# The residual rows' scale and bias after each norm move from VectorE to GpSimd, ahead of GpSimd's row loads

## The chip, the cores and the metric

One Trainium2 chip, all 8 cores running the same program on their own rows with shared weights; no core waits for another. The metric is device time in microseconds (us) of the slowest core.

## What is computed

One step of a two-layer decoder. Each layer is three sub-layers, so there are six (n = 0 to 5): 0, 2, 3 and 5 are gated feed-forward blocks (SwiGLU, 1024 to 2816 and back), 1 (`EVEN`) is attention with retention heads, 4 (`ODD`) a gated short convolution. Around every sub-layer stands the same code (fp32 throughout):

```python
sh, sc, g = mods[:, :, 3*n], mods[:, :, 3*n+1], mods[:, :, 3*n+2]       # rows that depend on the conditioning vector
f = sublayer(x * (1.0 + sc) + sh)
x = layernorm(ALPHA * x + g * f, ln_g[n], ln_b[n])                       # ... * g + b ; 0.5 * g in feed-forward blocks
```

## The kernel before

Sub-layer 0 and the projections of sub-layer 1 run on all 512 positions. From the output projection of sub-layer 1 on ("the last part", from about 745 us of the profiled span), each core keeps only its own `ROWS` = 68 rows, so every tile of the residual stream `own_x` is 68 partitions by 1024 columns, and time goes by weights. Each weight matrix is a stream of 1 MB chunks (128 x 2048 fp32, `raw`), loaded by SP's queue into 11 slots. A chunk is then cut in two: ScalarE writes the high part (`w_hi`, L1090), VectorE subtracts it (`w_lo <- raw, w_hi`, L1320), and TensorE multiplies with three products per tile (`parts`, L690). VectorE and ScalarE cut two chunks ahead of TensorE (`lead`), in three buffer sets. SP may load into a slot once VectorE has cut the chunk that was in it (`lo_dve`).

Every engine's order is written out by hand, and engines wait for each other through semaphores.

`norm(n)` on VectorE (L1684 on) ends sub-layer n. It adds the gated output to `own_x`, takes mean and variance, makes the next sub-layer's input `h_row` from two premixed rows (m_sc, m_sh), cuts one weight chunk, makes `h_lo`, and only then finishes `own_x` itself: subtract mean and multiply by 1/deviation (L1715), multiply by `m_lng` (L1716), add `m_lnb` (L1717). L1717 raises `mods_free`. VectorE waits for that count itself and goes on with the next sub-layer's cuts.

GpSimd has almost nothing to do in this part: for n = 2 to 5 it waits for `mods_free` and then issues eight loads of rows for the next sub-layer: m_gate in two pieces (L658, L659), m_lng and m_lnb (L670), and, while another sub-layer follows, m_sc and m_sh in two pieces each (L658, L659). For n = 5 there are only the first four. These tiles are single: they may be overwritten only after the norm before has read them.

`prepare(n, step)` on VectorE premixes the loaded rows in four steps. Step 0 waits for all eight loads (`mods_in`), and in a feed-forward block halves m_gate (L1674). It stands in group 4 of 11 of a feed-forward block and in group 2 of 6 of the convolution (n = 4), after that group's two cuts. In a feed-forward group, VectorE's work is: two cuts, `hid_lo` of the group before (L1731), `prepare` in groups 4 to 7, and `gated` (L1745), which TensorE transposes (L1036) after the first product of the next group.

In the text below, A, B and C are the three cuts that follow a norm on VectorE (the chunks of groups 1 and 2 of the next sub-layer), and "the norm of n" is `norm(n)`; its row loads serve sub-layer n + 1.

Of the kernel before, what the change touches and what calls it, by code (L numbers as in the profile page):

```python
# [25 lines left out]
MIX = NH * HD  # L26
# [11 lines left out]
ROWS = PR + SLOTS  # L38
# [7 lines left out]
NSUB = 6  # L46
EVEN, ODD = 1, 4
# [208 lines left out]
def build_step(nc, a, out):  # L256
# [7 lines left out]
    with ExitStack() as ctx:  # L264
# [197 lines left out]
        def _(sp):  # L462
# [106 lines left out]
                    w_refill(AT["out", 0, g, 0])  # L569

            sp.wait_ge(ev("drained"), TT * len(ROUNDS))
            sp.dma_start(mask[:, :], a["t_mask"]).then_inc(ev("mask_in"), 16)
            for g in range(len(EVEN_GROUPS)):
                for q in range(2):
                    w_refill(AT["in", EVEN, g, q])
# [26 lines left out]
            while next_w[0] < NW:  # L602
# [1 line left out]
                    sp.wait_ge(ev("cu_made"), 2)  # L604
                    sp.dma_start(out["u"], cu[:, :]).then_inc(ev("stored"), 16)
                load_chunk()
            sp.wait_ge(ev("y_made"), 1)
            sp.dma_start(out["y"], x[0:ROWS, 0, :]).then_inc(ev("stored"), 16)
            sp.wait_ge(ev("stored"), 16 * 4)

# [1 line left out]
        @block.gpsimd  # L612
        def _(pool):
            def gather(table, into, s, done):

                pool.indirect_dma_start(out=into, out_offset=None, in_=table,
                                        in_offset=bass.IndirectOffsetOnAxis(ap=page_rows[:, s:s + 1], axis=0)).then_inc(ev(done), 16)

            pool.memset(cond_act[:, :, :], 0.0).then_inc(ev("cond_blank"), 1)

            for j in range(2, TT):
                pool.wait_ge(ev(f"x_in{j}"), 16)
                pool.wait_ge(ev("first_p_made"), 2)
                pool.tensor_tensor(h_rows[0][j][:, :], x[:, j, :], first_mods["f_scp"][:, :], ALU.mult).then_inc(ev("scaled"), 1)
            e_lng, e_lnb, e_sc0, e_sh0, e_scp, e_shp = next_mods.values()
            for j in range(TT):
                pool.wait_ge(ev("normed"), j + 1)
                if j >= 2:
                    pool.wait_ge(*late("turned", EVEN, 2 * (j - 1)))
                for half in range(2):  # L630
                    w = slice(half * 512, half * 512 + 512)
                    row = h_rows[EVEN][j % 2][:, w]
                    pool.tensor_tensor(row, x[:, j, w], (e_scp if j else e_sc0)[:, w], ALU.mult).then_inc(ev("scaled"), 1)  # L633
                    pool.wait_ge(ev("scaled"), TT - 2 + 2 * j + half + 1)
                    pool.tensor_tensor(row, row, (e_shp if j else e_sh0)[:, w], ALU.add).then_inc(ev("h_row"), 1)

            pool.wait_ge(ev("ada_used"), 2 * NADA)
            pool.memset(p_pad[:, :, :, :], 0.0).then_inc(ev("p_blank"), 1)
            pool.wait_ge(ev("rows_known"), 1)
            for s in range(SLOTS):  # L640
                gather(a["cache_logf"], lf_past[:, s, :, :].rearrange("p g h -> p (g h)"), s, "lf_in")
            pool.wait_ge(ev("w_used"), FREE_FROM)
            pool.wait_ge(ev("fg_made"), 1)
            for s in range(SLOTS):
                gather(a["cache_k"], pages[:, s, :, :].rearrange("p g c -> p (g c)"), s, f"k_in{s}")

            pool.wait_ge(ev("kr_copied"), TT)
            for j in range(TT):
                pool.tensor_tensor(by_head(kr_tok[:, j, :]), by_head(kr_tok[:, j, :]),
                                   tail[:, j, :].unsqueeze(2).to_broadcast([128, NH, HD]), ALU.mult).then_inc(ev("tail_made"), 1)  # L650
            for s in range(SLOTS):
                pool.wait_ge(ev("k_read"), RUN // 2 * (s + 1))
                gather(a["cache_v"], pages[:, s, :, :].rearrange("p g c -> p (g c)"), s, f"v_in{s}")

            def load_rows(tile, v):

                w = slice(v * D, (v + 1) * D)
                pool.dma_start(tile[0:PR, :], mods[0, w].partition_broadcast(PR)).then_inc(ev("mods_in"), 16)  # L658
                pool.dma_start(tile[PR:ROWS, :], mods[1:3, w]).then_inc(ev("mods_in"), 16)  # L659

            def load_next(n):

                load_rows(m_sc, 3 * n + 4)
                load_rows(m_sh, 3 * n + 3)

            def load_norm(n):

                load_rows(m_gate, 3 * n + 2)
                for tile, name in ((m_lng, "ln_g"), (m_lnb, "ln_b")):
                    pool.dma_start(tile[0:ROWS, :], a[name][n].partition_broadcast(ROWS)).then_inc(ev("mods_in"), 16)  # L670


            pool.wait_ge(ev("scored"), NH)
            load_next(EVEN)
            pool.wait_ge(ev("ret_state_made"), 2)
            load_norm(EVEN)
            for n in range(EVEN + 1, NSUB):
                pool.wait_ge(ev("mods_free"), n - EVEN)
                load_norm(n)
                if n + 1 < NSUB:  # L680
                    load_next(n)
# [3 lines left out]
        def _(pe):  # L685
# [293 lines left out]
                mm = pe.matmul(ps[0:ROWS, 3, :], to_slot[:, s, :], own_out[:, s, :], start=s == 0, stop=s == SLOTS - 1)  # L979
            mm.then_inc(ev("slots_placed"), 1)  # L980
            pe.wait_ge(ev("ret_state_made"), 2)
            for half, ready in ((1, "ret_cat_made"), (0, "fox_cat_made")):
                pe.wait_ge(ev(ready), 1)
                for t in range(4):
                    mm = pe.transpose(turned_bank(half)[:, t, :], cat[:, half * 512 + t * 128:half * 512 + (t + 1) * 128], ident[0:ROWS, 0:ROWS])
                mm.then_inc(ev("cat_turned"), 1)
# [324 lines left out]
        def _(dve):  # L1311
# [266 lines left out]
                dve.tensor_scalar(s_past[:, s, :, RUN], ps[:, 7, s * NH:(s + 1) * NH], cst("only_first"), None, ALU.add  # L1578
                                  ).then_inc(ev("s_new_read"), 1)

            dve.wait_ge(ev("mask_in"), 16)
            dve.wait_ge(ev("q_wide_made"), SLOTS)

            def masked_scores(h):
# [71 lines left out]
            chain(dve.reciprocal(head_dev[:, :], head_dev[:, :]))  # L1656
            chain(dve.tensor_tensor(by_head(o_ret[:, :]), by_head(centred[:, :]), per_head(head_dev), ALU.mult))
            dve.wait_ge(ev("gr_made"), 1)
            dve.tensor_tensor(cat[:, MIX:], o_ret[:, :], gate_r[:, :], ALU.mult).then_inc(ev("ret_cat_made"), 1)
            dve.wait_ge(ev("slots_placed"), 1)  # L1660
            dve.tensor_tensor(cat[:, 0:MIX], cat[:, 0:MIX], ps[0:ROWS, 3, :], ALU.add).then_inc(ev("fox_cat_made"), 1)
            for k, half in enumerate((1, 0)):
                dve.wait_ge(ev("cat_hi"), k + 1)
                tiles = slice(4 * half, 4 * half + 4)
# [19 lines left out]
            def norm(n):  # L1684

                last = AT["out", n, (FG if n in FFN else 4) - 1, 0]
                for half in range(2):
                    w = slice(half * 512, half * 512 + 512)
                    dve.wait_ge(*((ev("w_used"), last + 1) if half else (ev("half_out"), n)))
                    chain(dve.tensor_tensor(y_weighted[:, w], ps[0:ROWS, 4 + half, :], m_gate[0:ROWS, w], ALU.mult))  # L1690
                    chain(dve.scalar_tensor_tensor(own_x[:, w], own_x[:, w], ALPHA, y_weighted[:, w], ALU.mult, ALU.add))  # L1691
                    link(dve.bn_stats(stats[0:ROWS, half, :], own_x[:, w]))
                u = mean_of(ROWS)
                if n + 1 < NSUB:

                    halves = [slice(half * 512, half * 512 + 512) for half in range(2)]
                    scaled = lambda w: link(dve.scalar_tensor_tensor(h_row[:, w], own_x[:, w], moments[0:ROWS, u, 0:1], own(m_sc)[:, w],
                                                                     ALU.subtract, ALU.mult))
                    scaled(halves[0])
                    invert(ROWS, u)  # L1700
                    for half, w in enumerate(halves):
                        if half:
                            scaled(w)
                            rest()
                        dve.scalar_tensor_tensor(h_row[:, w], h_row[:, w], rstd[0:ROWS, u:u + 1], own(m_sh)[:, w], ALU.mult, ALU.add
                                                 ).then_inc(ev("h_row"), 1)
                    cut_until(last + lead(last))
                    for half in range(2):
                        dve.wait_ge(*late("h_hi", n + 1, half + 1))
                        tiles = slice(4 * half, 4 * half + 4)  # L1710
                        dve.tensor_tensor(h_lo[:, tiles, :], turned_bank(6 + half), h_hi[:, tiles, :].bitcast(F32), ALU.subtract
                                          ).then_inc(ev("h_lo"), 1)
                else:
                    invert(ROWS, u)
                chain(dve.tensor_scalar(own_x, own_x, moments[0:ROWS, u, 0:1], rstd[0:ROWS, u:u + 1], ALU.subtract, ALU.mult))  # L1715
                chain(dve.tensor_tensor(own_x, own_x, own(m_lng), ALU.mult))  # L1716
                dve.tensor_tensor(own_x, own_x, own(m_lnb), ALU.add).then_inc(ev("mods_free" if n + 1 < NSUB else "y_made"), 1)  # L1717
                if n + 1 < NSUB:
                    dve.wait_ge(ev("mods_free"), n)

            for g in range(4):
                c = AT["out", EVEN, g, 0]
# [142 lines left out]
```

## Time and profile before

| | us |
|---|---|
| median of 3 runs | 1163.86 (1163.21 to 1254.44) |
| profiled execution | 1168.82 |
| span of its slowest core (core 6) | 1167.0 |
| spans of all cores | 1156.7 to 1167.0 |
| TensorE busy, slowest core | 1034.9 (89%) |
| VectorE busy | 728.7 (62%) |
| ScalarE busy | 430.7 (37%) |
| GpSimd busy | 61.9 (5%) |

Busy time is from the slowest core. A busy share is an average over the whole span; the stretch from 745 us on has other limits than the start. Start times in the rows below are us from the start of that core's span. In the profiled execution all cores show a mean granted TensorE clock of 0.921 to 0.927.

### The profile page before, as it was taken

Reading aid. Unit: us, or ns where it says so; the run is one execution under the profiler, and the core shown is the slowest. Engines: PE = TensorE matmul, PEld = TensorE weight load, DVE = VectorE, ACT = ScalarE, POOL = GpSimd, SP = SyncE. Lnnn points to the kernel's source line nnn. Section 1 sums busy time; section 2 is a strip of 40 time slices with the busy share of each in tenths; the row PEclk is TensorE's granted clock in tenths of the full one; section 3 lists DMA queues with packets and bytes.
Section 4 is the critical chain, followed back from the end, with each engine's and each line's share of the span. In section 5 each row is a group of like instructions: output and inputs, shape, how many; then the busy total and the mean of one; then the engine's idle time right before and its main releaser. Section 6 shows DMA issues by size and latency. Waiting matters only on the chain.

```text
span 1167.0 us, 11709 instructions; the slowest of 8 cores (1156.7 to 1167.0 us)
## 1 busy us (share of the span) xinstructions
PE 1034.9 (89%) x4721; PEld 673.7 (58%) x4721; DVE 728.7 (62%) x744; ACT 430.7 (37%) x409; POOL 61.9 (5%) x70
## 2 busy tenths in 40 slices
PE   5497999999999999958998789969989997767995
PEld 1264567866668766746785357635545564434663
DVE  0644355455553455575533575499989989589986
ACT  1212122112222122222324531347767775435773
POOL 0200000000000000027000201010001001000000
PEclk9889899999999999988999855789999998888998
DMA  7988786268883377641323815769999999967970
GB/s 230 327 308 243 257 295 257 108 229 287 294 289 139 131 290 294 168 164 44 108 109 138 294 38 190 227 233 348 337 341 313 358 343 333 329 233 231 342 282 10
DMA packets 42170, 276.98 MB, mean 237 GB/s; under 512 B 6440, under 2 KB 6824, under 8 KB 10884
## 3 DMA queue, kind: packets, MB, share of 16 engines
q1 hardware_dynamic: 38852, 261.37, 64.6%
q0 software_dynamic: 3264, 14.86, 4.1%
q8 instruction: 37, 0.61, 0.2%
q14 instruction: 17, 0.14, 0.1%
HBM read 274.76 MB, written 1.44 MB: 237 GB/s over the span
## 4 chain that ended last, share of the span: by engine, by line
PE 69%; DVE 16%; DMA 7%; ACT 4%; issue 2%; POOL 1%; SPq 1%; DVEq 0%; ACTq 0%
PE ps L690 55%; PE ps L711 6%; DVE w_lo L1320 6%; DMA ada_w<-w_ada 2%; ACT w_hi L1090 2%; DMA m_sh<-mods 2%; DMA e_lnb<-ln_b 1%; PE ps L924 1%; DMA const<-t_const 1%; PE ps L948 1%; POOL h_rows L633 1%; PE ps L735 1%; PE ps L952 1%; DMA out_k<-kf_own 1%; DVE x L1691 1%
## 5 line engine op out<-in xcount | busy, mean ns | idle before, releaser
L1320 DVE TENSOR_TENSOR w_lo<-raw,w_hi 128x2048 fp32r<-128x2048 f32 x166 | 379.1, 2290 | 284.7 <-ACT w_hi L1090 270.8
L1090 ACT ACTIVATE w_hi<-raw 128x2048 fp32r<-128x2048 f32 x166 | 317.3, 1913 | 331.3 <-PE ps L690 319.5
L690 PE MATMUL ps<-w_hi,h_hi 128*68 128x512 f32 (+1 forms) x416 | 167.0, 402 | 22.5 <-DVE w_lo L1320 19.0
L690 PE MATMUL ps<-w_hi,h_lo 128*68 128x512 f32 (+1 forms) x416 | 165.3, 397 | 0.0
L690 PE MATMUL ps<-w_lo,h_hi 128*68 128x512 f32 (+1 forms) x416 | 165.0, 397 | 0.0
L690 PE MATMUL ps<-h_hi,w_hi 128*128 128x512 f32 x384 | 159.1, 414 | 1.4 <-DVE h_lo L1359 1.4
L690 PE MATMUL ps<-h_lo,w_hi 128*128 128x512 f32 x384 | 151.4, 394 | 0.0
L690 PE MATMUL ps<-h_hi,w_lo 128*128 128x512 f32 x384 | 151.1, 393 | 0.0
L690 PEld LDWEIGHTS ps<-h_hi,w_hi 128*128 128x128 f32 x384 | 73.0, 190 | 69.5 <-issue 54.5
L690 PEld LDWEIGHTS ps<-w_hi,h_hi 128*68 128x68 f32 (+1 forms) x416 | 63.3, 152 | 57.9 <-DVE w_lo L1320 23.0
L711 PE MATMUL ps<-ada_w,cond_act 128*32 128x512 f32 x576 | 78.9, 623 | 10.2 <-DMA ada_w<-w_ada 10.2
L690 PEld LDWEIGHTS ps<-w_lo,h_hi 128*68 128x68 f32 (+1 forms) x416 | 63.0, 151 | 34.0 <-issue 1.0
L690 PEld LDWEIGHTS ps<-h_lo,w_hi 128*128 128x128 f32 x384 | 72.9, 190 | 16.6
L690 PEld LDWEIGHTS ps<-h_hi,w_lo 128*128 128x128 f32 x384 | 73.2, 191 | 13.3
L690 PEld LDWEIGHTS ps<-w_hi,h_lo 128*68 128x68 f32 (+1 forms) x416 | 63.3, 152 | 30.4 <-issue 1.0
L690 PE MATMUL ps<-w_hi,g_hi 128*128 128x512 f32 x176 | 68.6, 390 | 0.2
L690 PE MATMUL ps<-w_lo,g_hi 128*128 128x512 f32 x176 | 68.5, 389 | 0.0
L690 PE MATMUL ps<-w_hi,g_lo 128*128 128x512 f32 x176 | 68.5, 389 | 0.0
L690 PE MATMUL ps<-w_hi,hid_hi 128*68 128x512 f32 x148 | 59.9, 405 | 3.7 <-DVE w_lo L1320 3.7
L690 PE MATMUL ps<-w_hi,hid_lo 128*68 128x512 f32 x148 | 59.5, 402 | 0.0
L690 PE MATMUL ps<-w_lo,hid_hi 128*68 128x512 f32 x148 | 59.3, 401 | 0.0
L1131 ACT ACTIVATE silu_big<-ps 128x512 f32<-128x512 f32 x22 | 13.1, 598 | 97.7 <-PE ps L690 97.7
(278 smaller groups left out, 1028.3 us busy)
## 6 DMA issues: line engine op xcount, KB each, us to landing
raw<-w_all SPq DMA_DIRECT2D x166, 1024.0 KB, 12.6
ada_w<-w_ada SPq DMA_DIRECT2D x72, 1024.0 KB, 9.5
x<-x_in SPq DMA_DIRECT2D x4, 512.0 KB, 11.1
m_lng<-ln_g POOLq DMA_DIRECT2D x5, 272.0 KB, 6.7
m_lnb<-ln_b POOLq DMA_DIRECT2D x5, 272.0 KB, 9.5
m_gate<-mods POOLq DMA_DIRECT2D x5, 264.0 KB, 4.5
decay<-t_decay SPq DMA_DIRECT2D x1, 1088.0 KB, 10.4
m_sc<-mods POOLq DMA_DIRECT2D x4, 264.0 KB, 12.1
```

The lines of the kernel that those rows point to most:

```text
L633: pool.tensor_tensor(row, x[:, j, w], (e_scp if j else e_sc0)[:, w], ALU.mult).then_inc(ev("scaled"), 1)
L690: mm = pe.matmul(into, l, r, start=first and step == 0, stop=final and step == 2)
L711: mm = pe.matmul(into[32 * u:32 * u + 32, :], cond_act[:, i % 2 * 4 + u, :], ada_w[i % ADA_RING][:, u, :], start=i % 2 == 0 and (u > 0 or ...
L735: mm = pe.matmul(ps[:, 2 * (g % 2) + u, :], cst(sel), ada_sums[g % 2][:, :], start=True, stop=True)
L924: mm = pe.matmul(ps[:, 4 + h % 2, j * ROWS:(j + 1) * ROWS], kr_t[half_of(h), h // 2, j * 128:(j + 1) * 128], qr_t[half_of(h), h // 2, :], ...
L948: mm = pe.matmul(ps[0:ROWS, 6, columns], probs_t[h % 2][:, j, :], vf_tok[:, j, columns], start=j == 0, stop=j == TT - 1)
L952: pe.matmul(ps[0:ROWS, 7, columns], ret[h % 2][:, j, :], vr_tok[:, j, columns], start=j == 0, stop=False)
L1090: act.activation(w_hi[cut][:, :], raw[slot][:, :], ACT.Identity).then_inc(ev("hi_done"), 1)
L1131: act.activation(silu_big[:, u, :], ps[:, first_bank + 2 * u, :], ACT.Silu).then_inc(ev("silu"), 1)
L1320: dve.tensor_tensor(w_lo[cut][:, :], raw[slot][:, :], w_hi[cut][:, :].bitcast(F32), ALU.subtract).then_inc(ev("lo_dve"), 1)
L1691: chain(dve.scalar_tensor_tensor(own_x[:, w], own_x[:, w], ALPHA, y_weighted[:, w], ALU.mult, ALU.add))
```

## The change

After the norms of n = 1 to 4, VectorE only centres `own_x` (L1715) and raises `own_centred`. GpSimd waits for it, multiplies by m_lng, waits for its own multiplication, adds m_lnb, raises `mods_free`, and then issues the row loads as before. VectorE no longer waits for `mods_free` after the norm; it waits for it at the start of the next norm. The last norm (n = 5) stays on VectorE. Some semaphores are merged (mask_in into gates_in, the two cat events into one, y_made into mods_free), with the same order of waits.

```diff
             load_norm(EVEN)
+            own_rows = x[0:ROWS, 0, :]
             for n in range(EVEN + 1, NSUB):
+                pool.wait_ge(ev("own_centred"), n - EVEN)
+                pool.tensor_tensor(own_rows, own_rows, m_lng[0:ROWS, :], ALU.mult).then_inc(ev("own_scaled"), 1)
+                pool.wait_ge(ev("own_scaled"), n - EVEN)
+                pool.tensor_tensor(own_rows, own_rows, m_lnb[0:ROWS, :], ALU.add).then_inc(ev("mods_free"), 1)
                 pool.wait_ge(ev("mods_free"), n - EVEN)
                 load_norm(n)
...
             def norm(n):

                 last = AT["out", n, (FG if n in FFN else 4) - 1, 0]
+                if n > EVEN:
+                    dve.wait_ge(ev("mods_free"), n - EVEN)
...
-                chain(dve.tensor_scalar(own_x, own_x, moments[0:ROWS, u, 0:1], rstd[0:ROWS, u:u + 1], ALU.subtract, ALU.mult))
-                chain(dve.tensor_tensor(own_x, own_x, own(m_lng), ALU.mult))
-                dve.tensor_tensor(own_x, own_x, own(m_lnb), ALU.add).then_inc(ev("mods_free" if n + 1 < NSUB else "y_made"), 1)
+                centred_own = dve.tensor_scalar(own_x, own_x, moments[0:ROWS, u, 0:1], rstd[0:ROWS, u:u + 1], ALU.subtract, ALU.mult)
                 if n + 1 < NSUB:
-                    dve.wait_ge(ev("mods_free"), n)
+                    centred_own.then_inc(ev("own_centred"), 1)
+                else:
+                    chain(centred_own)
+                    chain(dve.tensor_tensor(own_x, own_x, own(m_lng), ALU.mult))
+                    dve.tensor_tensor(own_x, own_x, own(m_lnb), ALU.add).then_inc(ev("mods_free"), 1)
```

## Rows read from the trace of the kernel before

**Rows 1.** The page's busy time, share of the span and instructions, two engines.

```profile
PE 1034.9 (89%) x4721; PEld 673.7 (58%) x4721; DVE 728.7 (62%) x744; ACT 430.7 (37%) x409; POOL 61.9 (5%) x70
```

**Rows 2.** The chain that ended last, after the norm of n = 4: start, us, work.

```profile
1062.09 1.23 DVE x L1716
1063.34 1.23 DVE x L1717
1064.60 2.31 DVE w_lo L1320
1066.94 2.98 PE ps L690 x12
```

**Rows 3.** Timeline, TensorE's first product after cut A, n = 1, 2, 3.

```profile
780.59 0.45 PE L690 MATMUL ps<-w_hi,h_hi 128*68 128x512 f32 x1 [1.08 <-DVE w_lo L1320]
...
884.39 0.45 PE L690 MATMUL ps<-w_hi,h_hi 128*68 128x512 f32 x1
...
988.41 0.45 PE L690 MATMUL ps<-w_hi,h_hi 128*68 128x512 f32 x1 [0.97 <-DVE w_lo L1320]
```

**Rows 4.** Timeline of GpSimd, first and last row loads after the norms.

```profile
778.50 0.52 POOL L658 DMA_DIRECT2D m_gate<-mods  x1 [33.32 <-DVE x L1717]
...
782.09 0.51 POOL L659 DMA_DIRECT2D m_sh<-mods  x1
882.30 0.54 POOL L658 DMA_DIRECT2D m_gate<-mods  x1 [99.71 <-DVE x L1717]
...
886.05 0.51 POOL L659 DMA_DIRECT2D m_sh<-mods  x1
986.17 0.54 POOL L658 DMA_DIRECT2D m_gate<-mods  x1 [99.61 <-DVE x L1717]
```

**Rows 5.** DMA issues, last load landing (us from issue), after n = 1 and 2.

```profile
m_sh<-mods POOLq DMA_DIRECT2D x1, 8.0 KB, 13.6
...
m_sh<-mods POOLq DMA_DIRECT2D x1, 8.0 KB, 21.6
```

**Rows 6.** Timeline of VectorE where step 0 of `prepare` waits for loads.

```profile
805.07 0.68 DVE L1674 TENSOR_SCALAR m_gate<-m_gate 68x1024 f32<-68x1024 f32 x1
...
908.87 0.68 DVE L1674 TENSOR_SCALAR m_gate<-m_gate 68x1024 f32<-68x1024 f32 x1
...
1011.85 4.49 DVE L1320 TENSOR_TENSOR w_lo<-raw,w_hi 128x2048 fp32r<-128x2048 f32 x2 [10.56 <-DMA m_sh<-mods]
```

**Rows 7.** Timeline of TensorE: group 4's transposes, then matmuls after an idle stretch.

```profile
909.93 0.34 PE L1036 MATMUL ps<-const,gated 68*128 68x68 f32 x2
...
1014.20 0.69 PE L690 MATMUL ps<-w_hi,h_hi 128*68 128x512 f32 x1 [8.46 <-DVE w_lo L1320]
1014.69 0.63 PE L690 MATMUL ps<-w_hi,h_lo 128*68 128x512 f32 x1
...
1017.62 0.40 PE L690 MATMUL ps<-w_lo,h_hi 128*68 128x512 f32 x1
```

**Rows 8.** Timeline where GpSimd and VectorE both compute from SBUF.

```profile
41.76 6.29 POOL L624 TENSOR_TENSOR h_rows<-x,f_scp 128x1024 f32<-128x1024 f32 x2 [40.70 <-DMA x<-x_in]
42.49 3.36 DVE L1401 TENSOR_TENSOR h_rows<-x,f_scp 128x1024 f32<-128x1024 f32 x1
...
521.35 2.28 DVE L1320 TENSOR_TENSOR w_lo<-raw,w_hi 128x2048 fp32r<-128x2048 f32 x1
...
521.37 3.38 POOL L633 TENSOR_TENSOR h_rows<-x,e_sc 128x512 f32<-128x512 f32 x1
```

**Rows 9.** Lines L624 and L1320 by form: ns min/median/max.

```profile
L624 POOL TENSOR_TENSOR h_rows<-x,f_scp x2: 3006/3158/3310, 41.8 to 44.7; 128x1024 f32<-128x1024 f32 x2
...
L1320 DVE TENSOR_TENSOR w_lo<-raw,w_hi x166: 2279/2293/2295, 54.5 to 1148.3; 128x2048 fp32r<-128x2048 f32 x166
```

**Rows 10.** Busy time by stretch: PE PEld DVE ACT POOL, clock, DMA share, GB/s.

```profile
780.00:784.00 4.00, 3.41 (x16) 2.12 (x17) 4.00 (x4) 2.55 (x4) 2.60 (x6) 1.00 0.91 213
...
884.00:888.00 4.00, 3.86 (x19) 2.26 (x18) 3.83 (x4) 3.52 (x4) 2.56 (x5) 1.00 0.93 305
```

More of the change, by code:

```diff
@@ L571, in _ @@
             sp.wait_ge(ev("drained"), TT * len(ROUNDS))
-            sp.dma_start(mask[:, :], a["t_mask"]).then_inc(ev("mask_in"), 16)
+            sp.dma_start(mask[:, :], a["t_mask"]).then_inc(ev("gates_in"), 16)
             for g in range(len(EVEN_GROUPS)):
@@ L606, in _ @@
                 load_chunk()
-            sp.wait_ge(ev("y_made"), 1)
+            sp.wait_ge(ev("mods_free"), NSUB - EVEN)
             sp.dma_start(out["y"], x[0:ROWS, 0, :]).then_inc(ev("stored"), 16)
@@ L981, in _ @@
             pe.wait_ge(ev("ret_state_made"), 2)
-            for half, ready in ((1, "ret_cat_made"), (0, "fox_cat_made")):
-                pe.wait_ge(ev(ready), 1)
+            for k, half in enumerate((1, 0)):
+                pe.wait_ge(ev("cat_made"), k + 1)
                 for t in range(4):
@@ L1579, in _ @@
                                   ).then_inc(ev("s_new_read"), 1)
-            dve.wait_ge(ev("mask_in"), 16)
+            dve.wait_ge(ev("gates_in"), 16 * 5)
             dve.wait_ge(ev("q_wide_made"), SLOTS)
@@ L1658, in _ @@
             dve.wait_ge(ev("gr_made"), 1)
-            dve.tensor_tensor(cat[:, MIX:], o_ret[:, :], gate_r[:, :], ALU.mult).then_inc(ev("ret_cat_made"), 1)
+            dve.tensor_tensor(cat[:, MIX:], o_ret[:, :], gate_r[:, :], ALU.mult).then_inc(ev("cat_made"), 1)
             dve.wait_ge(ev("slots_placed"), 1)
-            dve.tensor_tensor(cat[:, 0:MIX], cat[:, 0:MIX], ps[0:ROWS, 3, :], ALU.add).then_inc(ev("fox_cat_made"), 1)
+            dve.tensor_tensor(cat[:, 0:MIX], cat[:, 0:MIX], ps[0:ROWS, 3, :], ALU.add).then_inc(ev("cat_made"), 1)
             for k, half in enumerate((1, 0)):
```

## The prediction

> **What bounds the kernel now.** I read the page first. TensorE is busy 89% of the span, VectorE 62%, GpSimd 5% [rows 1]. That makes VectorE look like an engine with room and GpSimd like a free one, but these are averages over the span; the change only touches the stretch from 775 us on, so that stretch decides. There VectorE has little room. A weight chunk costs TensorE 2.98 us at most [rows 2] and VectorE 2.29 us for its cut [rows 9], and in four of the groups of a feed-forward block a premix of a row comes on top.
>
> The chain of waits shows what the three finishing operations cost. After the norm of n = 4 it runs through L1716 and L1717 into cut A and only then into TensorE [rows 2]. From the start of L1716 to the start of cut A it is 1064.60 - 1062.09 = 2.5 us. The timeline of TensorE shows how much of these 2.5 us it really stood still: 1.08 us after n = 1, 0.97 after n = 3, and nothing after n = 2 [rows 3]. After n = 4 cut A ends at 1066.91 and the product starts at 1066.94 [rows 2], so TensorE waited there too; I take 0.9 us, as in n = 1 and 3. So at most 1.1 us a norm can be won, not 2.5.
>
> The second thing to see is what else hangs on L1717: the eight row loads. GpSimd issues the first 0.3 us after it, at 778.50, 882.30 and 986.17, and the last 3.6 to 3.75 us later [rows 4]. The last one lands 13.6 us (n = 1) and 21.6 us (n = 2) after its issue [rows 5], at 795.7 and 907.65. VectorE needs them at 805.07 and 908.87 [rows 6]. The margin is 9.4 us after n = 1 and 1.2 us after n = 2. After n = 3 there is none: VectorE waits 10.56 us for them, until 1011.85 [rows 6], and TensorE stands for 8.46 us [rows 7]. Whatever delays `mods_free` is paid there in full.
>
> **What GpSimd's operations cost.** The nearest row is L624, the same operation with the same 1024 columns, but on 128 partitions (here 68). I take the duration to go by columns. Both executions of it, and the VectorE operation beside them, are stretched. GpSimd's second one runs to 41.76 + 6.29 = 48.05; VectorE's L1401 held on until 42.49 + 3.36 = 45.85 [rows 8]; the difference is 2.2 us, and that is GpSimd's own time. VectorE's L1401 took 3.36 us, where a tensor_tensor of 1024 columns takes 1.23 [rows 2]: it stood for 2.1 us, as long as a GpSimd operation. The reverse stands at 521: cut L1320 runs its usual 2.28 us, and GpSimd's 512 columns, begun 0.02 us later, take 3.38 us, that is the cut and then 1.1 us of their own [rows 8]. So these two engines take turns, each for a whole instruction, when both compute from SBUF. Bounds for one GpSimd operation of 1024 columns: 2.2 us, and the 3.3 us that the longer L624 is recorded with [rows 9]. I take 2.2.
>
> In these rows a cut blocks GpSimd, and another tensor_tensor is blocked by it; no cut is ever blocked (the longest of 166 is 2.295 us [rows 9]). A cut reads two tiles in SBUF just as L1401 does, so I take it to be blocked too. The Trainium skill, SBUF — State Buffer, section "Who interferes with whom", has the rule for this: a VectorE instruction with two SBUF inputs and a GpSimd instruction that reads SBUF exclude each other for a whole instruction. By it cuts would be blocked both ways, and the sum is the one below; if cuts never waited, it would be the first rival's.
>
> **The order after a norm.** VectorE ends the centring and goes straight to cut A, which needs no answer from anyone; GpSimd must first be told. So in n = 1, 2 and 4: A (2.3), multiply (2.2), B (2.3), add (2.2), C. GpSimd, already waiting, gets in ahead of VectorE's next cut, as at 42.5. From the end of the centring to `mods_free` that makes 9.0 us, against 2.5 before: the loads go out 6.5 us later. In n = 3 a memset and two tiny copies stand between centring and A, which lets GpSimd go first: multiply, A, add make 6.7 us, and the loads go out 4.2 us later.
>
> **Cuts.** For n = 4, counted from 1062.1: A is ready at 1064.4, and TensorE wants it at 1066.94 - 0.9 = 1066.0, so the 0.9 us are won. B follows the multiplication: 1068.9, wanted at 1069.0. C follows the addition: 1062.1 + 3 x 2.29 + 2 x 2.2 = 1073.4. Before, TensorE began with C at about 1066.94 + 2 x 2.98 = 1072.9, and the transposes of a group stand between, so 1073.0. The win is given back, and 0.4 us with it. The same holds for n = 1 (+0.4). For n = 2 it is +0.5 at most, inside the next term. In n = 3 VectorE reaches its wait for loads anyway, so nothing of it shows.
>
> **Loads, n = 2.** They land at 907.65 + 6.5 = 914.15, needed at 908.87: VectorE stands 5.3 us in step 0 in group 4. `gated` of group 4 stands behind it on VectorE; TensorE transposed it at 909.93, without a wait [rows 7]; now it stands 5.3 us. After idle stretches of that order TensorE comes back at the lower clock: after the 8.46 us of n = 3, some 8 matmuls are recorded with 0.63 us instead of 0.40 before it is at the upper level again [rows 7]. That is 8 x 0.23 = 1.8 us. Sum for n = 2: 7.1 us.
>
> **Loads, n = 1.** They land at 795.7 + 6.5 = 802.2, if they are as quick as now, and 8.0 us later (810.2), if they take the 21.6 us of n = 2 [rows 5]. Needed: 805.4. They are quick now because the weight traffic is thin when they start (213 GB/s in 780 to 784, against 305 in 884 to 888 [rows 10]); 6.5 us later it is full. In the middle, 806.2, VectorE stands 0.8 us. I take that; the ends are 0 and 4.8 us (with the clock 6.6).
>
> **Loads, n = 3.** Landing goes by issue: +4.2 us on the wait of 10.56. The end with VectorE first is +6.5.
>
> **n = 4.** Only four loads, needed 25 us later: hidden. Waiting for `mods_free` at the start of the next norm costs nothing, GpSimd's work ended some 70 us before. The renamed semaphores cost nothing: same waits, same order. If these covers were gone it would show as a wait at L1690.
>
> **Sum.** 0.4 + 0.8 (n = 1) + 7.1 (n = 2) + 4.2 (n = 3) + 0.4 (n = 4) = +12.9 us. Against the profiled execution (1168.8, of which 1167.0 is span) that is 1181.7; the median of the runs shown lies 5.0 us under it, so 1163.9 + 12.9 = 1176.8, rounded 1177.
>
> **Rivals.**
> 1. *No exclusion of cuts.* GpSimd's 4.4 us run beside them. TensorE wins 1.1 + 0.9 us; the loads go out 4.4 + 0.1 - 2.5 = 2.0 us later, costing 0.8 at n = 2 and 2.0 at n = 3. Sum +0.8: 1165. For it: no cut in the trace is ever blocked. Against it: L1401. Chance 0.12.
> 2. *GpSimd first everywhere.* Loads 4.2 us late: n = 1 fits (799.9), n = 2 costs 3.0 + 1.8, n = 3 4.2. Cut B comes at 2 x (2.2 + 2.3) = 9.0 us after the centring, about 0.9 us after TensorE wants it: twice 0.9. Sum +10.8: 1175. In practice my forecast's neighbour. Chance 0.2.
> 3. *Slower by over 2%.* One mechanism: the late loads land in heavier weight traffic and take longer, and that is paid at n = 1, 2 and 3, three times. 2% are 23.3 us, 10.4 more than my sum. If the last load takes about 25 us from issue to landing instead of 21.6, n = 2 and 3 each cost 3.4 more, and in n = 1 the last load lands at 782.09 + 6.5 + 25 = 813.6, 8.2 us late instead of 0.8, plus 1.8 of clock. That makes 12.9 + 6.8 + 9.2 = +28.9: 1193. As n = 1 alone costs 4.8 + 1.8 = 6.6 at 21.6 us (+18.7 in all), and each further us is paid three times, it decides from about 23.1 us on. Against it: 21.6 is already measured in full traffic. Chance 0.08.
> 4. *A gain.* The moved work is hidden, and the loads are too: -1.1 - 1.0 - 0.9 = -3.0, 1161. Against it: the 10.56 us wait, which is on the path. Chance 0.04.
>
> **How the numbers follow.** My own case has 0.56, and 1177 is its value. Its neighbours run from 1165 (rival 1) to about 1186: n = 1 at 6.6, n = 3 at 6.5 and n = 2 at 7.1 make +21 to +22. Leaving out rival 4, half of 3 and the edge, the range is 1164 to 1186. A measurement of this kernel can tell about 2% from no change, so the bounds are 1140.6 and 1187.1. All of my case, rivals 1, 2 and 4 lie within: faster 0.01, same 0.9, slower 0.09.
>
> **What would show it.** In the profile after: GpSimd's L-lines of the multiplication and addition recorded with over 4 us where they wait for a cut, and cuts (L1320) with a maximum near 4.4 us; the first row load 9.3 us after the centring in n = 1, 2, 4 and 7.0 in n = 3; a new wait of VectorE for m_sh of about 5 us in the middle of n = 2, with TensorE idle at L1036; the old wait in n = 3 longer. I am wrong if cuts stay at 2.29 us, if the loads' time to land shrinks when they start later, or if a wait for m_sh of more than 5 us comes up in n = 1.

## The result, and the profile after

| | before | changed |
|---|---|---|
| median | 1164.38 | 1175.6 (4 runs, 1175.26 to 1175.99) |
| ratio, 95% interval | | 1.008 (1.0051 to 1.0109) |
| span of the slowest core, profiled | 1167.0 | 1173.9 |

The changed kernel is slower by 0.8%, some 9 to 11 us, which is within the 2% of "same" and clear of the noise. The forecast was 1177.

To see where the time went, the last part is cut at the centring of `own_x` on VectorE (L1715 before, L1722 after). "Stretch n" runs from the centring after the norm of n to the one after the next norm. It holds what the norm of n leaves behind. In us, median over the eight cores; each number is the difference of two start times:

| stretch | before | changed | difference | predicted |
|---|---|---|---|---|
| 1 | 103.80 | 104.39 | +0.6 | +1.2 |
| 2 | 103.87 | 111.34 | +7.5 | +7.1 |
| 3 | 78.65 | 79.26 | +0.6 | +4.2 |
| 4 | 96.99 | 97.62 | +0.6 | +0.4 |
| sum | 383.3 | 392.6 | +9.3 | +12.9 |

In four of the runs below (the moves at n = 2, at n = 3 and at n = 1 and 4, and the 24 memsets) cores 0 to 3 ran at a lower clock whatever the kernel, so their stretches are the medians of cores 4 to 7 and their totals are not used.

First the page of the changed kernel, busy time and the group of the cuts (line, operation, tiles, count, busy us and mean ns, idle before them):

```profile
PE 1044.2 (89%) x4721; PEld 677.2 (58%) x4721; DVE 726.4 (62%) x736; ACT 430.9 (37%) x409; POOL 96.5 (8%) x78
...
L1325 DVE TENSOR_TENSOR w_lo<-raw,w_hi 128x2048 fp32r<-128x2048 f32 x166 | 387.0, 2338 | 290.6 <-ACT w_hi L1095 278.7
```

Eight instructions left VectorE [rows 1], 9.8 us of work (8 of 1.22 us). Its busy time fell by only 2.3 us, because the cuts' recorded time grew from 166 x 2.29 = 380 to 387.0 us. GpSimd's rose by 34.6 us for eight operations, 4.3 us each and not 2.2. The lines by form (ns min/median/max) say both:

```profile
L1325 DVE TENSOR_TENSOR w_lo<-raw,w_hi x166: 2277/2293/4051, 54.8 to 1155.2; 128x2048 fp32r<-128x2048 f32 x166
...
L680 POOL TENSOR_TENSOR x<-x,m_lng x4: 4392/4395/4547, 773.3 to 1068.5; 68x1024 f32<-68x1024 f32 x4
...
L682 POOL TENSOR_TENSOR x<-x,m_lnb x4: 4331/4339/4348, 777.7 to 1073.0; 68x1024 f32<-68x1024 f32 x4
```

The longest cut is 4.05 us, where it was 2.295 [rows 9]. The timeline after the norm of n = 1, VectorE and then GpSimd (start, us), has the order:

```profile
772.39 0.80 DVE L1722 TENSOR_SCALAR x<-x,moments,rstd 68x1024 f32<-68x1024 f32 x1
773.11 2.28 DVE L1325 TENSOR_TENSOR w_lo<-raw,w_hi 128x2048 fp32r<-128x2048 f32 x1
777.51 2.31 DVE L1325 TENSOR_TENSOR w_lo<-raw,w_hi 128x2048 fp32r<-128x2048 f32 x1 [2.12 <-ACT w_hi L1095]
779.74 0.41 DVE L1754 TENSOR_TENSOR gated<-silu_a,ps 68x256 f32<-68x256 f32 x1
781.01 5.44 DVE L1325 TENSOR_TENSOR w_lo<-raw,w_hi 128x2048 fp32r<-128x2048 f32 x2 [0.86 <-ACT w_hi L1095]
```

```profile
773.27 4.39 POOL L680 TENSOR_TENSOR x<-x,m_lng 68x1024 f32<-68x1024 f32 x1 [30.62 <-DVE x L1722]
777.75 4.35 POOL L682 TENSOR_TENSOR x<-x,m_lnb 68x1024 f32<-68x1024 f32 x1
782.39 0.56 POOL L658 DMA_DIRECT2D m_gate<-mods  x1 [0.29 <-POOL x L682]
```

Cut A runs 773.11 to 775.4; the multiplication was ready at 773.27 and ends at 777.66, so it stood behind A for 2.1 us and then took 2.3. B starts as it ends. The addition is ready at 777.75, stands behind B until 779.8 and ends at 782.1. C and D, begun at 781.01, take 5.44 us instead of 4.5: C stood the last us of the addition. The first load goes out 9.2 us after the end of the centring (782.39 - 773.19), where it had been 2.8. `gated`, which reads PSUM and one SBUF tile, keeps its 0.41 us in between.

The new wait of VectorE in stretch 2 and the old one in stretch 3 (timeline of VectorE; compare [rows 6]):

```profile
912.46 0.69 DVE L1679 TENSOR_SCALAR m_gate<-m_gate 68x1024 f32<-68x1024 f32 x1 [4.87 <-DMA m_sh<-mods]
...
1016.58 4.49 DVE L1325 TENSOR_TENSOR w_lo<-raw,w_hi 128x2048 fp32r<-128x2048 f32 x2 [8.99 <-DMA m_sh<-mods]
```

and what TensorE does at these two places (compare [rows 7]):

```profile
913.54 0.49 PE L1041 MATMUL ps<-const,gated 68*128 68x68 f32 x2 [4.84 <-DVE gated L1754]
913.78 0.67 PE L695 MATMUL ps<-w_hi,h_hi 128*68 128x512 f32 x1
914.25 0.63 PE L695 MATMUL ps<-w_hi,h_lo 128*68 128x512 f32 x1
...
918.52 0.56 PE L695 MATMUL ps<-w_lo,h_hi 128*68 128x512 f32 x1
918.91 0.39 PE L695 MATMUL ps<-w_hi,h_hi 128*68 128x512 f32 x1
...
1018.93 0.70 PE L695 MATMUL ps<-w_hi,h_hi 128*68 128x512 f32 x1 [6.90 <-DVE w_lo L1325]
```

In stretch 2 TensorE stands 4.84 us, and then works at the lower clock for 12 matmuls, 913.78 to 918.9, which take 5.1 us instead of 12 x 0.23 = 2.8: 2.3 us more. Together 7.1 us. In stretch 3 its wait has become shorter, 6.90 instead of 8.46, although the loads go out later (the lower clock after it lasts for 13 matmuls, to 1024.5, instead of about 8). The DMA issues say why that can be: m_sh's last piece, issued at 890.41 (n = 2) and 1002.01 (n = 3), took

```profile
m_sh<-mods POOLq DMA_DIRECT2D x1, 8.0 KB, 22.0
...
m_sh<-mods POOLq DMA_DIRECT2D x1, 8.0 KB, 14.6
```

us to land. Before, it was 21.6 us for n = 2 [rows 5], and for n = 3 the wait had ended at 1011.85 [rows 6], 22.0 after an issue at 989.8.

One core of the same execution went the other way. On core 1 the last load of n = 2 was issued at 877.93, as late as on the others, but landed in 16.5 us and not in 20 to 22.6: its stretch 2 is 104.45 us, with no wait for rows. Its last load of n = 3 then took 20.1 us, where the seven others have 13.6 to 16.3, VectorE waited 14.55 us, and its stretch 3 is 83.9 us. The two issues, n = 2 and n = 3:

```profile
m_sh<-mods POOLq DMA_DIRECT2D x1, 8.0 KB, 16.5
...
m_sh<-mods POOLq DMA_DIRECT2D x1, 8.0 KB, 20.1
```

Which of the steps in these readings hold is for the experiments.

### The profile page after: what moved, and what is told of

It is laid out like the page before. It is cut to its first block, busy times and chain, and to the rows that moved or that the text cites. A ratio compares the mean times of both kernels' runs of the same rounds, so it can differ in the third digit from the quotient of the medians.

```text
span 1173.9 us, 11710 instructions; the slowest of 8 cores (1158.0 to 1173.9 us)
## 1 busy us (share of the span) xinstructions
PE 1044.2 (89%) x4721; PEld 677.2 (58%) x4721; DVE 726.4 (62%) x736; ACT 430.9 (37%) x409; POOL 96.5 (8%) x78
## 4 chain that ended last, share of the span: by engine, by line
PE 67%; DVE 13%; DMA 9%; ACT 5%; POOL 3%; issue 2%; SPq 1%; DVEq 0%; ACTq 0%
PE ps L695 53%; PE ps L716 6%; DVE w_lo L1325 4%; DMA m_sh<-mods 3%; ACT w_hi L1095 3%; DMA ada_w<-w_ada 2%; DMA e_lnb<-ln_b 1%; PE ps L929 1%; DMA mods<-mod_row 1%; POOL x L680 1%; POOL x L682 1%; PE ps L953 1%; POOL h_rows L633 1%; DMA const<-t_const 1%; PE ps L740 1%
## 5 line engine op out<-in xcount | busy, mean ns | idle before, releaser
L1325 DVE TENSOR_TENSOR w_lo<-raw,w_hi 128x2048 fp32r<-128x2048 f32 x166 | 387.0, 2338 | 290.6 <-ACT w_hi L1095 278.7
L695 PE MATMUL ps<-w_hi,h_hi 128*68 128x512 f32 (+1 forms) x416 | 169.3, 407 | 20.9 <-DVE w_lo L1325 17.7
L695 PEld LDWEIGHTS ps<-h_hi,w_hi 128*128 128x128 f32 x384 | 73.0, 190 | 69.4 <-issue 54.5
L695 PEld LDWEIGHTS ps<-h_hi,w_lo 128*128 128x128 f32 x384 | 73.3, 191 | 13.4
L1136 ACT ACTIVATE silu_big<-ps 128x512 f32<-128x512 f32 x22 | 13.1, 598 | 97.6 <-PE ps L695 97.6
```

Source lines behind the costliest of these rows:

```text
L695: mm = pe.matmul(into, l, r, start=first and step == 0, stop=final and step == 2)
L1136: act.activation(silu_big[:, u, :], ps[:, first_bank + 2 * u, :], ACT.Silu).then_inc(ev("silu"), 1)
L1325: dve.tensor_tensor(w_lo[cut][:, :], raw[slot][:, :], w_hi[cut][:, :].bitcast(F32), ALU.subtract).then_inc(ev("lo_dve"), 1)
```

## The experiments

"Stretches" are given as above.

### The change at n = 2 alone, and at n = 3 alone

The moved operations and their waits stand behind a test; a norm that is not in `MOVED` keeps VectorE's three operations.

```diff
+MOVED = (2,)                 # second kernel: (3,)
...
-                pool.wait_ge(ev("own_centred"), n - EVEN)
-                pool.tensor_tensor(own_rows, own_rows, m_lng[0:ROWS, :], ALU.mult).then_inc(ev("own_scaled"), 1)
+                if n - 1 in MOVED:
+                    pool.wait_ge(ev("own_centred"), MOVED.index(n - 1) + 1)
+                    pool.tensor_tensor(own_rows, own_rows, m_lng[0:ROWS, :], ALU.mult).then_inc(ev("own_scaled"), 1)
...
-                if n + 1 < NSUB:
+                if n in MOVED:
                     centred_own.then_inc(ev("own_centred"), 1)
```

> The change at the norm of n = 2 alone; n = 1, 3 and 4 as before. Stretches are counted from the centring after one norm to the centring after the next (median over cores: before 103.8, 103.9, 78.7, 97.0 us for n = 1 to 4; changed kernel 104.4, 111.3, 79.3, 97.6). Theory (late loads stall group 4; the stall lets the weight stream catch up, so the next loads land quickly): stretch 1 103.8, stretch 2 +7.5 (111.3), and stretch 3 shorter than before by about 6 us (72 to 73), because its loads now go out at the old time and land in about 15 us, as in the changed kernel, not in 22; stretch 4 97.0. Sum +1.5 us, 1166. Rival (each stretch pays for itself, and stretch 3 is cheap to delay whatever happens before it): stretch 3 stays at 78.7, sum +7.5 us, 1172.

> The change at the norm of n = 3 alone; n = 1, 2 and 4 as before. Theory (the loads after n = 3 landed quickly in the changed kernel only because the stall in n = 2 had drained the weight traffic): without that stall they go out 6.5 us later and still take about 22 us, so the wait of 10.6 us grows by 5 to 6.5 and stretch 3 from 78.7 to about 84.5; 1170. Rival (loads that start later in this stretch find less traffic anyway): stretch 3 grows by 0.7 as in the changed kernel, 79.4; 1165.

| stretch | 1 | 2 | 3 | 4 |
|---|---|---|---|---|
| before | 103.8 | 103.9 | 78.7 | 97.0 |
| n = 2 alone | 104.6 | 109.8 | 75.1 | 97.0 |
| n = 3 alone | 103.8 | 103.9 | 84.8 | 97.0 |

At n = 3 alone the stretch is 6.2 us longer (84.43 to 84.97 on the four cores), ten times the 0.6 of the full change. The rival falls: it is not cheap to be late there. VectorE's waits on core 4 and the issue of the last load:

```profile
DVE w_lo L1327 <- DMA m_sh<-mods: 15.9, 1, 15.9
...
m_sh<-mods POOLq DMA_DIRECT2D x1, 8.0 KB, 21.5
```

At n = 2 alone, stretch 3 is shorter than before, as expected, but by 3.6 and not 6 us, and it scatters (70.2 to 77.2). The loads of n = 3 landed in 13.9 to 20.9 us there. The expected 7.5 in stretch 2 was 6.0 here; the core with the shortest of them, 106.0, had a load that landed in 18.5 us, and it has the longest stretch 3, 77.2. So a stall in stretch 2 does go with something given back in stretch 3. How much, one run of this pair doesn't settle. Stretch 1, which should have stayed at 103.8, is 104.6, because two of the four cores have 105.5; that is not explained.

### The change at n = 2 and n = 3

`MOVED = (2, 3)`, nothing else.

> The change at the norms of n = 2 and n = 3, with 1 and 4 as before. Theory (the stall of stretch 2 drains the weight traffic, and that makes the loads of stretch 3 land quickly): stretch 1 103.8, stretch 2 about 111, stretch 3 79.3 to 80.5 and not 84.8 as with n = 3 alone, the last load of n = 3 landing in 14 to 17 us and not 21.5. Rival (what n = 1 does is needed as well, or the moves simply add up: 6.0 + 6.1): stretch 3 at 84.8.

Ratio 1.0067 (1.0051 to 1.0083). Stretches 103.8, 111.2, 79.4, 97.0. The moves don't add up: stretch 3 is 79.4 with the move at n = 2 ahead of it, and 84.8 without. The DMA of core 2, from the first load's issue to the last one's landing (queue: packets, MB, share; issues: us to land):

```profile
q1 hardware_dynamic: 561, 4.17, 71.3%
q0 software_dynamic: 576, 1.39, 28.2%
raw<-w_all SPq DMA_DIRECT2D x4, 1024.0 KB, 13.4
...
m_sh<-mods POOLq DMA_DIRECT2D x1, 8.0 KB, 14.8
```

and of core 4 with n = 3 alone, in the same place:

```profile
q1 hardware_dynamic: 849, 6.16, 77.7%
q0 software_dynamic: 576, 1.39, 17.6%
raw<-w_all SPq DMA_DIRECT2D x4, 1024.0 KB, 20.3
```

Both kernels issue their loads at the same point of the stretch (9.3 to 9.4 us after the centring) and cut in the same rhythm. The edit differs only at n = 2, so what happened there changes how the stretch begins: after it, a weight chunk lands in 13.4 us instead of 20.3, 4.17 MB of weights pass beside the row loads instead of 6.16, and the rows take 14.8 us instead of 21.5. This accounts for what the full change does in stretch 3: 6.5 us later at the start, 7 us sooner on the way, because of the move at n = 2. That it is the stall, and not the moved operations there, is what core 1 of the changed kernel speaks for: same operations, no stall, and slow loads in stretch 3. It is not a strict rule: core 6 of this run has a stretch 2 of only 106.7 and its load of n = 3 still took 15.0 us. The bytes beside a load are no independent measure, as a longer flight sees more of them.

### The change at n = 1 and n = 4

`MOVED = (1, 4)`.

> The change at the norms of n = 1 and n = 4 alone, where no loads become late. Theory (VectorE and GpSimd take turns at SBUF for whole instructions, which gives the won 0.9 to 1.1 us back): stretches 1 and 4 each 0.6 us longer (104.4, 97.6), 2 and 3 as before within 0.5; +1.2 us in all, 1165.6. Rival (the moved operations are hidden and only late loads cost): stretches 1 and 4 each 0.9 shorter (102.9, 96.1), 1162.6.

Stretches 104.4, 103.9, 79.6, 97.7: stretches 1 and 4 are 0.6 us longer each, with no wait for rows in them. The rival, a gain of 0.9, falls. Stretch 3 came out 0.9 longer, in a part that this kernel doesn't touch; the four cores have 79.2 to 80.0, against 78.2 to 80.9 over the cores of the kernel before. That is the size of difference in stretch 3 that one profile doesn't resolve.

### Late loads without the moved operations

The kernel before, and GpSimd is idle for a while first:

```diff
                 pool.wait_ge(ev("mods_free"), n - EVEN)
+                for k in range(IDLES):
+                    pool.memset(idle_tile[:, :], 0.0).then_inc(ev("idled"), 1)
+                    pool.wait_ge(ev("idled"), IDLES * (n - EVEN - 1) + k + 1)
                 load_norm(n)
```

> The kernel before, with VectorE doing all its work on own_x, but GpSimd spends about 6.5 us on 24 small memsets of a tile that nobody reads between mods_free and the first row load. They read nothing. Theory (the late loads are the main cost, the turns at SBUF a small one): stretches 104.0, 111.0, 79, 97.0, so about +8 us of the +9.5 that the changed kernel shows; 1172. Rival (the turns are the main cost): about +1 us, 1165.

> The kernel before with 4 memsets (0.3 us each) between mods_free and the first row load: the loads go out 1.1 us later and nothing else changes. Theory (stretch 2 has a margin of 1.1 to 1.7 us on most cores, stretch 3 none): stretches 103.8, 103.9 to 104.1, 79.8, 97.0; +1.2 us in all. Rival (stretch 2 has no margin): stretch 2 at 105.

With 24 memsets the first load goes out 9.4 us after the centring, as in the changed kernel (timeline of GpSimd, core 4):

```profile
772.35 6.56 POOL L682 MEMSET idle_tile<- 128x144 f32 x24 [33.10 <-DVE x L1722]
779.21 0.52 POOL L660 DMA_DIRECT2D m_gate<-mods  x1 [0.29 <-POOL idle_tile L682]
```

| stretch | 1 | 2 | 3 | 4 |
|---|---|---|---|---|
| 24 memsets | 108.4 | 109.7 | 84.3 | 97.0 |
| 4 memsets | 103.8 | 103.9 | 80.3 | 97.0 |

Stretch 2 is the expected one in kind (+5.8): late loads alone make most of the +7.5. Stretch 4 has no late load and costs nothing. But stretches 1 and 3 missed, by +4.4 and +5.3. In stretch 1 the loads landed in 18.9 to 22.7 us, in the changed kernel in 13.6 to 15.3 over its eight cores, at the same point of the stretch. The DMA of stretch 1, core 4 here and core 6 of the changed kernel, over the flight of the loads:

```profile
q1 hardware_dynamic: 794, 5.76, 77.9%
...
m_sh<-mods POOLq DMA_DIRECT2D x1, 8.0 KB, 18.9
```

```profile
q1 hardware_dynamic: 541, 4.01, 70.1%
...
m_sh<-mods POOLq DMA_DIRECT2D x1, 8.0 KB, 14.3
```

Here VectorE's cuts weren't held up, so SP's loads into their slots weren't either; in the changed kernel the turns at SBUF delay the first cuts. It fits that this spares the row loads, and so does stretch 1 with 4 memsets, where the cuts aren't held up either and the loads, only 1.1 us later, take 15.7 to 19.6 us. But no run held up the cuts alone, so it is argued and not shown. For stretch 3 it means that a stall in stretch 2 is not enough by itself to make the late loads quick (84.3 here, with one in stretches 1 and 2); in the runs where they were quick it came together with the moved operations. Nor is the chunks' time to land the cause. In stretch 3 of this run, core 4, over the flight of the loads, the chunks are as quick as after the move at n = 2 and n = 3, and the rows are slow all the same:

```profile
raw<-w_all SPq DMA_DIRECT2D x4, 1024.0 KB, 12.4
...
m_sh<-mods POOLq DMA_DIRECT2D x1, 8.0 KB, 20.4
```

What sets a row load's time to land stays open.

With 4 memsets the loads go out 1.1 us later: ratio 1.000 (0.9984 to 1.0017), stretch 2 unchanged at 103.9, stretch 3 +1.6 us. The margin of a little over 1 us in stretch 2 is real (six of the eight cores don't wait, two wait 0.3 us), and there is none in stretch 3.

### GpSimd writes, but reads nothing

Scale and bias of `own_x` are left out at n = 1 to 4; memsets stand in their place.

```diff
-                pool.tensor_tensor(own_rows, own_rows, m_lng[0:ROWS, :], ALU.mult).then_inc(ev("own_scaled"), 1)
-                pool.wait_ge(ev("own_scaled"), n - EVEN)
-                pool.tensor_tensor(own_rows, own_rows, m_lnb[0:ROWS, :], ALU.add).then_inc(ev("mods_free"), 1)
+                for k in range(4):
+                    pool.memset(own_rows, 0.5).then_inc(ev("own_scaled" if k < 3 else "mods_free"), 1)
+                    if k < 3:
+                        pool.wait_ge(ev("own_scaled"), 3 * (n - EVEN - 1) + k + 1)
```

> The changed kernel, with GpSimd's multiplication and addition replaced by four memsets of the same 68 x 1024 rows, which write and read nothing; the scale and the bias of own_x at the norms of n = 1 to 4 are left out, and its values lost. From the memsets in the trace (128x576 in 0.58 us, 128x256 in 0.31) each takes about 1 us, so mods_free comes about 4.3 us after the centring. Theory (turns are taken because both engines read SBUF): no cut longer than 2.295 us, no memset stretched; the loads go out 1.8 us later than before; stretches 102.9, 104.5, 80.5, 96.2. Rival (GpSimd's writes block cuts too): cuts up to 3.3 us, memsets up to 3.3, stretches 1 and 4 at 104 and 97.3.

Ratio 0.9998 (0.9983 to 1.0012). Cuts by form, and GpSimd's memsets as a group and after the norm of n = 1:

```profile
L1326 DVE TENSOR_TENSOR w_lo<-raw,w_hi x166: 2278/2292/2295, 58.8 to 1144.5; 128x2048 fp32r<-128x2048 f32 x166
```

```profile
L681 POOL MEMSET x<- 68x1024 f32 x16 | 15.2, 949 | 295.1 <-DVE x L1723 294.4
```

```profile
770.37 3.96 POOL L681 MEMSET x<- 68x1024 f32 x4 [30.58 <-DVE x L1723]
774.62 0.52 POOL L658 DMA_DIRECT2D m_gate<-mods  x1 [0.29 <-POOL x L681]
```

No cut is longer than before and no memset is stretched, although cut A runs right beside them. So writing the same rows for 4 us holds up nothing; the instructions that did hold cuts up are those that also read. Stretches 103.8, 104.0, 80.9, 96.1. Stretch 4 shows the 0.9 us that TensorE wins when VectorE is relieved and nothing takes it back. Stretch 1 should have shown 0.9 too and shows none. The clock goes with that. In the kernel before, the wait of 1.03 to 1.08 us after cut A of n = 1 stands on three cores only (0, 3 and 6), whose mean granted clock from 6 us before the centring to 4 us after it is 0.68 to 0.69. The other five have 0.54 to 0.58 there: more of the matmuls ahead of cut A's product run at the lower level, TensorE arrives later and doesn't wait, and the product after cut A starts 5.69 us after the centring on core 1 (without a wait) as on core 6 (with one). Here all eight have 0.53 to 0.58, so at n = 1 there was no wait to win. Why the clock is lower for longer on some cores, no run shows. Stretch 3 has the loads 1.5 us later and is 2.2 longer.

### Loads that don't wait for the moved operations

m_sc, m_sh and m_gate are not read by scale and bias. In the first kernel (changed kernel, GpSimd computes) and the second (kernel before, VectorE computes) they are loaded when `h_row` is made:

```diff
+                pool.wait_ge(*late("h_row", n, 2))
+                if n + 1 < NSUB:
+                    load_next(n)
+                load_rows(m_gate, 3 * n + 2)
                 ...
                 pool.wait_ge(ev("mods_free"), n - EVEN)
-                load_norm(n)
-                if n + 1 < NSUB:
-                    load_next(n)
+                load_norm(n, gate=False)
```

The third and fourth also put `prepare` of the convolution one group later, with VectorE and with GpSimd doing the scale and bias:

```diff
-                        if g >= 2:
-                            prepare(n, g - 2)
+                        if g >= 3:
+                            prepare(n, g - 3)
...
                     convolve(1)
+                    prepare(n, 3)
```

> The changed kernel, but six of the eight loads (m_sc, m_sh, m_gate: not read by the moved operations) are issued as soon as h_row is made, 3.6 us before the centring ends; only m_lng and m_lnb wait for GpSimd's addition. Theory (late loads cost most, the turns at SBUF about 0.6 us each): no wait in stretch 2, the wait in stretch 3 shorter by some 8 us; stretches 104.4, 104.4, 71, 97.6; faster than the kernel before by about 6 us, 1158. Rival (m_lnb alone, issued 10 us after the centring, is as late as all eight were): stretch 2 still 111, 1175.

> The kernel before (VectorE does all of own_x) with the same six loads issued when h_row is made, m_lng and m_lnb after mods_free as now. Theory (landing of the rows sets stretch 3): stretches 103.8, 103.9, 73 to 75, 97.0; about 1159.5. If turns at SBUF are what the moved operations cost, this is as fast as or faster than the one with GpSimd's operations; if the moved operations win time once the loads are out of the way, that one is 2 to 3 us faster than this.

> The same, and in the convolution (n = 4) the four steps of prepare stand one group later (groups 3, 4, 5 and behind the second convolution). Theory: the wait for rows in stretch 3 is gone, with it the 8.5 us of TensorE and some 1.8 us of low clock; stretch 3 about 69, the others as before; 1154. Rival (something else ends last in stretch 3 once the rows are there, such as weights that have not landed): 73 or more.

> Early loads and late prepare as in the fastest kernel so far (1154.7), with the moved operations on GpSimd. Nothing waits for rows in it, so the difference to that kernel is what the move costs by itself. Theory (turns): stretches 104.4, 104.5, 70.0, 97.6, sum +2.5 us; 1157. Rival (the move wins once loads are out of the way): 1152 or less.

| | ratio to before | 1 | 2 | 3 | 4 |
|---|---|---|---|---|---|
| early, GpSimd | 0.9944 (0.9921 to 0.9966) | 104.4 | 104.5 | 73.3 | 97.6 |
| early, VectorE | 0.9937 (0.9920 to 0.9955) | 103.8 | 103.9 | 73.5 | 97.0 |
| early, late prepare, VectorE | 0.9904 (0.9870 to 0.9937) | 103.8 | 103.9 | 69.4 | 97.0 |
| early, late prepare, GpSimd | 0.9927 (0.9898 to 0.9955) | 104.4 | 104.5 | 69.3 | 97.6 |

All four lie within 2% of the kernel before, with intervals that leave out 1. With the order of the loads mended, the changed kernel's stretch 2 falls from 111.3 to 104.5 and its stretch 3 from 79.3 to 73.3, and its ratio to the kernel before from 1.008 to 0.9944. The lateness of six loads was most of the loss, and m_lng and m_lnb, still issued 9.2 us after the centring, harm stretch 2 no more. The gain in stretch 3 was 6 us and not 8; what VectorE waits for there is now m_lnb, 3.6 to 5.3 us.

The two pairs that differ in who multiplies and adds (and so in when m_lng and m_lnb go out) give the price of the move by itself: +0.6 in stretches 1, 2 and 4, both times, and nothing in stretch 3 that its scatter lets one see (68.2 to 69.7 over the cores of the third kernel). That is +1.8 and +1.7 us (375.8 against 374.0; 379.8 against 378.1), not the +2.5 expected for the last. The longest cut in the last kernel is 4.04 us:

```profile
L1328 DVE TENSOR_TENSOR w_lo<-raw,w_hi x166: 2272/2293/4039, 52.7 to 1136.2; 128x2048 fp32r<-128x2048 f32 x166
```

The third kernel is the fastest of all, 1154.7 us. Its TensorE no longer stands for rows after the norm of n = 3. These are its first two waits of the stretch, slowest core; the second is for the convolution's result and stands in the kernel before too, with 5.88 us:

```profile
984.62 0.45 PE L693 MATMUL ps<-w_hi,h_hi 128*68 128x512 f32 x1 [1.20 <-DVE w_lo L1323]
1019.15 0.72 PE L1063 MATMUL ps<-const,b_rows 68*128 68x68 f32 x4 [5.89 <-ACT b_rows L1301]
```

## Why the prediction came out right, and where a step missed

- *What bounds, and how little could be won* (at most 1.1 us a norm). Stretch 4 with the writing GpSimd shows 0.85 us. In stretch 1 the 1.08 us was the wait of the core that was read; five of the eight cores had none after n = 1, and nothing was won there.
- *GpSimd's price, 2.2 us for 1024 columns.* Right: 777.66 - 775.4 = 2.3. Rows on 68 partitions cost what 128 did.
- *Cuts are blocked as well as blocking.* Right; it had rested on a tensor_tensor of another line. Rival 1 is out, by the cut of 4.05 us and by the run in which GpSimd only writes. By the Trainium skill (SBUF — State Buffer, "Who interferes with whom") a VectorE instruction with two SBUF inputs contends with a GpSimd instruction that reads SBUF, and not with one that only writes it. The traces agree both ways: the longest cut is 4.05 us with a reading GpSimd and 2.295 with a writing one.
- *The order A, multiply, B, add, C.* Right for n = 1, 2 and 4, with 9.2 us to the first load (9.3 predicted). One detail was off: B stood for less than 1 us (recorded with 2.31, 3.14, 2.75 and 3.00 us after n = 1 to 4), as ScalarE's high part came late anyway (2.12 us of waiting for it after n = 1). So these norms don't show that a waiting GpSimd gets in ahead of a cut that is ready; none was. The cost of 0.4 us a stretch was 0.6.
- *GpSimd first in n = 3.* Wrong. The timeline has cut A at 989.09 and the multiplication at 989.09 too, recorded with 4.55 us: A went first there as well, and the first load left 9.3 us after the centring, not 7.0.
- *Loads, n = 2: +7.1 us.* Right, +7.5. VectorE waited 4.87 us instead of 5.3; the lower clock lasted for 12 matmuls and not 8.
- *Loads, n = 1: 0.8 us, landing in the middle between 13.6 and 21.6 us.* Mis-sized: 14.3 us on the slowest core, no wait. The full traffic that I had expected beside them appears in the run with memsets (18.9 to 22.7 us), where the cuts are not held up.
- *Loads, n = 3: "Landing goes by issue: +4.2 us".* The step that failed. Issued 6.5 us later, they took 14.6 us instead of 22.0, so the stretch cost 0.6. I had counted each stretch for itself, but the move at n = 2, whose stall I had priced, changes how long the loads of n = 3 take. With n = 3 alone the rule holds: +6.2 for 6.5. The prediction had named loads that land faster when they start later as a sign of being wrong, and in stretch 3 that sign came.
- *Sum.* +12.9 against +9.3 in the stretches; the medians are 11.2 apart, since the part ahead of the first norm, which the change doesn't touch, differs by some us from run to run. So 1177 against 1175.6 flatters the forecast, and that much is luck: in the stretches the sum was 3.6 us too high, over a quarter of it, and nearly all of that is stretch 3. The total doesn't pick the mechanism either, as rival 2 (*GpSimd first everywhere*) gave 1175; that one is out by the timeline, where A goes first after every norm and the first load leaves 9.2 to 9.3 us after the centring.

## What to carry to other kernels

Before work is moved to an idle engine, look at what that engine does next: here the moved 2.4 us of work cost 0.6 us a norm by themselves and 7.5 us in the stretch where they made the loads late, and issuing the loads that don't depend on them first took nearly all of the difference back. In these traces a VectorE instruction with two SBUF inputs and a reading GpSimd instruction take turns, so count a moved operation as still occupying VectorE for its own, longer time. A margin in a row of the profile is a first price list: with 1.2 us of it in stretch 2, a delay of 1.1 us was all but free, and one of 6.5 us was paid with the clock on top. But it holds only while the time to land stays the same, and an earlier stall can change that, as stretch 3 shows. And read a wait on more than one core before pricing it: the 1.08 us after n = 1 stood on three of eight.

## What the runs showed of the hardware

- GpSimd's recorded duration includes the time it stands for VectorE: 4.39 us for 2.2 us of work. So does a cut's, 4.05 for 2.29.
- The time of a row load from issue to landing ran from 12 to 24 us for the same 8 transfers. In like places of the stream it was 14.8 us where a weight chunk took 13.4 to land and 21.5 where one took 20.3, but also 20.4 where one took 12.4. (Where the loads go out after the norm; issued at `h_row`, the last piece of m_sh took 3.4 to 12.9 us.)
- After 4.84 us without work TensorE did 12 matmuls at the lower clock level, one every 0.43 us; after 6.90 us it did 13, and after 8.46 us it had been about 8 [rows 7]. The longer idle time was not followed by the longer stretch of low clock. The granted clock of the changed kernel is 0.50 in 913.78 to 918.9 and 1.00 in 919 to 925.
- Over the same 10 us around the norm of n = 1, the mean granted clock was 0.54 to 0.58 on five cores and 0.68 to 0.69 on three, in one execution of one kernel.
